# First layer: tokens load first, modulation and down-projections go by pairs of feature tiles, latents' norms applied behind the up-projections

### Which function is being tuned?

```python
mod  = split(silu(c)     @ w_mod[i] + b_mod[i], 6)      # latent tokens; shift and scale are its first two parts
modc = split(silu(c_ctx) @ w_mod[i] + b_mod[i], 6)      # context tokens
z  = modulate(rms_norm(h,  norm1_w), sh1,  sc1)  @ w_in     # modulate(h, shift, scale) = h * (1 + scale) + shift
zc = modulate(rms_norm(hc, norm1_w), csh1, csc1) @ w_in
# MLA branch: z[..., :384] q_down, the next 256 kv_down, the next 32 k_rope
def mla_queries(a, q_norm_w, w_q_up):
    q = to_heads(rms_norm(a[..., :384], q_norm_w) @ w_q_up, 8)
    return q[..., :64], q[..., 64:]                    # nope, rope
def mla_keys(a, kv_norm_w, w_kv_up):
    _, kv_down, k_rope = split_cols(a, A_SPLITS)
    kv = to_heads(rms_norm(kv_down, kv_norm_w) @ w_kv_up, 8)
    return kv[..., :64], k_rope, kv[..., 64:]
# then rope, softmax((q_nope.k_nope + q_rope.k_rope) * 96**-0.5) @ v by heads; in the second layer only latent tokens are queries
```

### Which lines change?

The tokens are loaded right after the constants and the first tile of parameters, and their turned copies are evacuated by VectorE and ScalarE in turn. In the first layer the modulation panels are taken in the order 0, 4, 1, 5, 2, 6, 3, 7, so that two of them give shift and scale of two feature tiles; behind each two comes one weight panel with the rows of these two feature tiles and all 672 down-projection columns. All six down-projection outputs accumulate at once, in banks 0 to 5. In both layers the latents are rounded without their RMS factor (the norm's weight is a per-partition scale), sums of squares are taken token by token, and the factor is multiplied in behind the up-projections: V by a per-token scale in ScalarE's evacuation, `kt` and `qt` by a broadcast row on VectorE. The second layer keeps whole panels, keys first; its norm is one pass shorter. ScalarE no longer evacuates `qt`. Two of the functions that read the new order are left out below, as are GpSimd's waits.

```diff
+        MOD_ORDER = (0, 4, 1, 5, 2, 6, 3, 7) + tuple(range(8, 48))
+        DOWN_TILES = ((QR, P), (QR + P, P), (C_KR - 64, QH), (2 * P, P), (0, P), (P, P))
+        N_DOWN = C_KR + ROPE
...
             if l == 0:
-                mods(8)
-            base["mla", l] = line(full(w, 8, 0, 256), full(w, 8, C_KV, 256), full(w, 8, 256, P),
-                                  full(w, 8, C_KR - 64, QH), full(a["mla_w_q_up"][l], 3, 0, 384),
-                                  full(a["mla_w_q_up"][l], 3, 384, 384), full(a["mla_w_kv_up"][l], 2, 0, D))
+                base["mla", l] = len(sizes)
+                for j in range(4):
+                    mods(2)
+                    line((2 * N_DOWN, lambda it, w=w, j=j: [((N_DOWN * i, 1, N_DOWN), rows(w, 2 * j + i, 1)[:, :, 0:N_DOWN]) for i in range(2)]))
+                line(*up)
+            else:
+                base["mla", l] = line(full(w, 8, C_KV, 256), full(w, 8, C_KR - 64, QH), full(w, 8, 256, P), full(w, 8, 0, 256), *up)
...
+            for j in range(4):
+                mod_rows(2 * j)
+                if j == 1:
+                    pe.wait_ge(*dve_done.at("par"))
+                if j:
+                    open_panel(pe, j - 1)
+                    hi, lo = down_k(2 * j - 2)
+                    for g in range(6):
+                        down_tile(g, 2 * j - 2, hi, lo)
+                mod_sum(2 * j)
+                mod_rows(2 * j + 1)
+                if j:
+                    hi, lo = down_k(2 * j - 1)
+                    for g in range(6):
+                        m = down_tile(g, 2 * j - 1, hi, lo)
+                    m.then_inc(panel_used, 1)
+                mod_sum(2 * j + 1)
...
+                if l == 0:
+                    open_panel(pe, p0 + 3)
+                    k6, k7 = down_k(6), down_k(7)
+                    for g in range(6):
+                        down_tile(g, 6, *k6)
+                        m = down_tile(g, 7, *k7)
...
+                        if g == 3:
+                            kv_norm()
...
+                token_rows("kv")
...
+                v_tile(0)
+                v_tile(1)
+                token_sums("q", (2, 0, 1))
+                pe.wait_ge(*dve_done.at((tg, "kr")))
+                v_tile(2)
+                token_rows("q")
+                v_tile(3)
...
                 dve_rstd(dve, tg, slice(0, T))
-                for k in range(8):
-                    m = dve.tensor_tensor(hn[:, k, :], h[:, k, :], stat[:], ALU.mult)
-                m.then_inc(*dve_done.tick((tg, "scaled")))
-                if l == 0:
-                    for m in range(3, 8):
+                for j in range(4):
+                    for m in (2 * j, 2 * j + 1):
                         mod_rows(m)
                         mod_vectors(m)
...
+                    dve.wait_ge(*dve_done.at(("mod", "vectors", 2 * j + 1)))
+                    factors(2 * j, 2 * j + 2)
+                    scaled(2 * j)
+                    scaled(2 * j + 1)
+                    lo_of(2 * j)
+                    lo_of(2 * j + 1)
+                    split_dve(dve, j)
...
-                    dve.tensor_copy(kt[0:64, hd % 2, :], bank[7][0:64, :]).then_inc(*dve_done.tick((tg, "kt", hd)))
-                    dve.wait_ge(*act_done.at((tg, "q", hd)))
+                    dve.tensor_tensor(kt[0:64, hd % 2, :], bank[7][0:64, :], stat2[0:64, :], ALU.mult).then_inc(*dve_done.tick((tg, "kt", hd)))
+                    dve.tensor_tensor(qt[0:QH, hd % 2, 0:TM], bank[6][0:QH, 0:TM], stat[0:QH, 0:TM], ALU.mult).then_inc(*dve_done.tick((tg, "q", hd)))
+                    dve.wait_ge(*dve_done.at((tg, "q", hd)))
                     dve.wait_ge(*pe_done.at((tg, "rot", hd)))
                     rope(qt[R, hd % 2, 0:S], bank[6][R, 0:S], (tg, "qk", hd))
```

More of the change, by code:

```diff
@@ L714, in _ @@
             pe.wait_ge(*pool_done.at("setup"))
[L715 to L718, removed]
+            pe.wait_ge(*loaded.at("first"))
+            pe.transpose(bank[0][:, 0:P], ptok[:, 0, :], ident).then_inc(*pe_done.tick("par first"))
             def mod_sum(m):
@@ L751, in _ @@
-            end("pe", "load")
+            pe.wait_ge(*loaded_x.at("x"))
+            pe.wait_ge(*dve_done.at("par first"))
+            for g in range(8):
+                half, t = g // 4, g % 4
+                if g >= 4:
+                    pe.wait_ge(*(act_done if g % 2 else dve_done).at(("xT", g - 4)))
+                for k in range(4):
+                    m = pe.transpose(bank[g % 4][:, k * P:(k + 1) * P], xtok[:, t, (4 * half + k) * P:(4 * half + k + 1) * P], ident)
+                m.then_inc(*pe_done.tick(("xT", g)))
@@ new lines, in _, with down_k @@
+            pe.wait_ge(*loaded_p.at("inputs"))
+            for j, n, c0 in ((1, 82, 0), (2, 48, P)):
+                m = pe.transpose(bank[4][:, c0:c0 + n], ptok[0:n, j, :], ident[0:n, 0:n])
+            m.then_inc(*pe_done.tick("par"))
+            pe_sum(pe, ("norm1", 0), 8, 6, slice(0, T))
+            end("pe", "load")
+            def down_k(k):
+                p = k // 2
+                pe.wait_ge(*dve_done.at((("norm1", 0), "lo", k)))
+                return [w_[p % 3][:, N_DOWN * (k % 2):N_DOWN * (k % 2) + N_DOWN] for w_ in (whi, wlo)]
@@ L753, in generic_f @@
+            end("pe", ("norm1", 0))
             def generic_f(l_tag, p, tiles, nk, width, cols, rhs_h, rhs_l, g0, banks=(4, 5, 6, 7), fresh=None):
@@ L892, in _ @@
                 TM = mix_tokens(l)
[L893 to L907, removed]
@@ L908, in _, with token_sums @@
-                pe.wait_ge(*dve_done.at((tg, "lat ready")))
-                for t in range(4):
+                def token_sums(name, ks):
+                    cols, _, _, _, b = latent(l, name)
+                    for n, k in enumerate(ks):
+                        pe.wait_ge(*act_done.at(((tg, name), "sq", k)))
+                    for t in range((cols.stop - cols.start) // P):
+                        for n, k in enumerate(ks):
+                            m = pe.matmul(bank[b][:, t:t + 1], square_of(name, k)[:, P * t:P * t + P], ones[:, 0:1], start=n == 0, stop=n == len(ks) - 1)
+                    m.then_inc(*pe_done.tick(((tg, name), "sums")))
@@ new lines, in token_rows, with kv_norm @@
+                def token_rows(name):
+                    cols, _, _, _, b = latent(l, name)
+                    pe.wait_ge(*dve_done.at(((tg, name), "diag")))
+                    pe.matmul(bank[b][:, cols], ones[:], pr[:, int(name == "q"), cols], start=True, stop=True).then_inc(*pe_done.tick(((tg, name), "rows")))
+                def kv_norm():
+                    if l == 0:
+                        pe.wait_ge(*dve_done.at(("mod", "vectors", 7)))
+                    token_sums("kv", (0, 1))
+                    pe.wait_ge(*dve_done.at((tg, "ev", "kr")))
+                    pe.matmul(bank[2][0:QH, 0:S], const("rot1", QH)[:, 0:QH], kr[0:QH, 0:S], start=True, stop=True
+                              ).then_inc(*pe_done.tick((tg, "krot")))
@@ L1484, in _ @@
             act.wait_ge(*pool_done.at("setup"))
-            act.wait_ge(*dve_done.at("par"))
+            act.wait_ge(*dve_done.at("par first"))
             for v in range(2):
@@ L1488, in _ @@
             m.then_inc(*act_done.tick("silu c"))
+            for g in (1, 3, 5, 7):
+                half, t = g // 4, g % 4
+                act.wait_ge(*pe_done.at(("xT", g)))
+                act.activation(h[:, 4 * half:4 * half + 4, P * t:P * t + P], bank[g % 4].rearrange("p (c n) -> p c n", c=4), ACT.Copy
+                               ).then_inc(*act_done.tick(("xT", g)))
             end("act", "load")
@@ L1558, in _, with hi_of, x_ready @@
                 tg = ("norm1", l)
[L1559 to L1563, removed]
+                TM = mix_tokens(l)
+                OT = TM // P
+                def hi_of(k):
+                    act.wait_ge(*dve_done.at((tg, "t", k)))
+                    for kind, c in KINDS:
+                        m = act.activation(xh[:, k, c], hn[:, k, c], ACT.Identity, bias=mod[:, 2 * l + kind, k:k + 1])
+                    m.then_inc(*act_done.tick((tg, "hi", k)))
+                def x_ready(k):
+                    if k % 4 == 0:
+                        act.wait_ge(*act_done.at(("xT", 3 + k)))
+                        act.wait_ge(*dve_done.at(("xT", 2 + k)))
+                if l:
+                    stage(act, "act", tg, ("ffn", l - 1))
+                act_squares(act, tg, [h[:, k, :] for k in range(8)], slice(0, T), 0, D, 6, (lambda k: None) if l else x_ready)
                 for k in range(8):
[L1565 to L1568, removed]
+                    hi_of(k)
+                    if l == 0 and k % 2:
+                        split_act(act, k // 2)
                 end("act", tg)
@@ L1572, in _ @@
                 p0 = base["mla", l]
[L1573 to L1592, removed]
[L1593 to L1594 removed]
+                def hi_latent(g, name, k):
+                    cols, hi, _, _, _ = latent(l, name)
+                    down_done(act, l, g)
```

(73 more changed lines are left out.)

261 lines of the change are left out of this document (138 added, 123 removed).

### Where does the old version spend its time?

One profiled execution on the slowest core, in us unless ns is written; L12 is line 12 of the kernel. 1 busy time (PEld: TensorE's weight loads), 2 busy tenths in 40 slices (PEclk: granted clock), 3 DMA queues, 4 the chain that ended last, 5 costly groups with the idle time before them and its releaser, 6 DMA issues. The chain is left out here.

```text
span 3167.6 us, 52699 instructions
## 1 busy us (share of the span) xinstructions
PE 2833.4 (89%) x20485; PEld 2510.6 (79%) x20485; DVE 1392.4 (44%) x2401; ACT 1214.5 (38%) x1775; POOL 1117.7 (35%) x456
## 2 busy tenths in 40 slices
PE   5799879799889999688798899899888999988898
PEld 3456667578779999556678899899778989977898
DVE  3444433423343433543544443533564353356533
ACT  1222213333244444332245444444454444444443
POOL 0100102023225555201033445455424545542453
PEclk7889989899989999888899999999899999998999
DMA  6255124523326666301134656466325645632463
GB/s 194 68 173 162 40 37 144 177 76 95 104 89 191 195 190 192 99 14 56 34 97 108 192 153 186 137 194 193 94 79 148 196 147 175 191 101 80 126 193 107
DMA packets 573731, 413.79 MB, mean 131 GB/s; under 512 B 37590, under 2 KB 552348, under 8 KB 573596
## 3 DMA queue, kind: packets, MB, share of 16 engines
q1 hardware_dynamic: 573596, 411.95, 44.0%
HBM read 410.84 MB, written 2.88 MB: 131 GB/s over the span
## 5 line engine op out<-in xcount | busy, mean ns | idle before, releaser
L534 POOL TENSOR_TENSOR wlo<-raw,whi 128x768 fp32r<-128x768 f32 x353 | 1019.7, 2892 | 1702.4 <-ACT whi L525 1695.3
L557 PE MATMUL psum<-xh_n,whi 128*128 128x256 f32 (+1 forms) x3208 | 934.1, 291 | 87.3 <-DVE rtmp L2432 22.0
L558 PE MATMUL psum<-xl_n,whi 128*128 128x256 f32 (+1 forms) x3208 | 916.5, 286 | 0.0
L559 PE MATMUL psum<-xh_n,wlo 128*128 128x256 f32 (+1 forms) x3208 | 915.6, 285 | 0.0
L534 DVE TENSOR_TENSOR wlo<-raw,whi 128x1280 fp32r<-128x1280 f32 x353 | 536.0, 1519 | 672.1 <-ACT whi L525 672.0
L525 ACT ACTIVATE whi<-raw 128x2048 fp32r<-128x2048 f32 x353 | 643.7, 1824 | 467.6 <-PE psum L856 175.3
L557 PEld LDWEIGHTS psum<-xh_n,whi 128*128 128x128 f32 x3208 | 616.3, 192 | 121.3 <-issue 65.4
L558 PEld LDWEIGHTS psum<-xl_n,whi 128*128 128x128 f32 x3208 | 619.2, 193 | 4.9
L559 PEld LDWEIGHTS psum<-xh_n,wlo 128*128 128x128 f32 x3208 | 618.6, 193 | 5.3
L854 PE MATMUL psum<-hidh,whi 128*128 128x256 f32 x1232 | 344.3, 279 | 9.2 <-issue 9.2
L856 PE MATMUL psum<-hidh,wlo 128*128 128x256 f32 x1232 | 344.0, 279 | 0.0
(11 more groups left out here) (319 smaller groups left out, 3769.5 us busy)
## 6 DMA issues: line engine op xcount, KB each, us to landing
raw<-in_ffn_w_in SPq DMA_DIRECT2D x176, 512.0 KB
raw<-in_w_in SPq DMA_DIRECT2D x140, 512.0 KB
raw<-in_w_ffn_in SPq DMA_DIRECT2D x132, 512.0 KB
raw<-in_w_mod SPq DMA_DIRECT2D x96, 512.0 KB
raw<-in_ffn_w_out SPq DMA_DIRECT2D x88, 512.0 KB
raw<-in_w_ffn_out SPq DMA_DIRECT2D x66, 512.0 KB
raw<-in_w_out SPq DMA_DIRECT2D x32, 512.0 KB
raw<-in_w_a_o SPq DMA_DIRECT2D x16, 256.0 KB
```

The costliest lines, as they stand in the source:

```text
L534: eng.tensor_tensor(wlo[slot][:, c0:c1], raw[raw_at[p0] % 3][:, c0:c1], whi[slot][:, c0:c1].bitcast(F32), ALU.subtract).then_inc(sem_, 1)
L557: pe.matmul(dst, sh, mh, start=start and n == 0, stop=False, skip_group_check=True)
L558: pe.matmul(dst, sh, ml, start=False, stop=False, skip_group_check=True)
L559: last = pe.matmul(dst, sl, mh, start=False, stop=n == len(pairs) - 1, skip_group_check=True)
```

### What were the times without the change?

| what | before |
|---|---|
| median of 3 runs | 3169.12 us (3157.54 to 3169.18) |
| the profiled execution: its time, its span | 3169.39 us, 3167.6 us |
| TensorE, VectorE, ScalarE, GpSimd busy, share of the span | 89%, 44%, 38%, 35% |
| granted TensorE clock, mean | 0.942 |
| 0:20, 20:40, 40:60, 60:80 us: TensorE busy | 5.74, 16.91, 9.51, 10.31 us |
| the same stretches: granted clock | 1.00, 1.00, 0.62, 0.53 |
| 80:100, 100:120, 120:140, 140:160 us: TensorE busy | 17.08, 18.09, 7.24, 17.11 us |
| the same stretches: granted clock | 0.83, 1.00, 0.67, 0.82 |
| DMA of 0:20, 20:40, 40:60, 60:80 us | 232, 234, 117, 187 GB/s |
| VectorE, first layer: reciprocal of 128x512 | 3.35 us |
| VectorE: product of three inputs, 128x512; modulation of 128x256; `xl` of 128x512 | 0.75; 0.40; 0.68 us |
| ScalarE: `xh` of 128x512; rounding of a panel of 1152 columns | 0.63; 1.17 us |
| GpSimd: `wlo` of 416 columns | 1.82 us |
| last down-projection matmul of the first layer begins | 115.97 us |

### What happened to the run time?

Faster: a run takes 1.4% less time than it did.

| what | before | changed |
|---|---|---|
| median, runs of the same session | 3164.85 us (4 runs) | 3122.2 us (3119.45 to 3127.44, 4 runs) |
| ratio to the kernel before, 95% interval | 1 | 0.9864 (0.9837 to 0.989) |
| span of the profiled execution | 3167.6 us | 3117.7 us |
| granted TensorE clock, mean of that execution | 0.942 | 0.951 |

The account below looks back on a forecast made before the run. TensorE was taken to bound the kernel, idling behind VectorE and the loads where the change acts. 3169 less 13 (first layer) and 20 (second layer), plus 10 (heads), gave 3146 us, range 3122 to 3165 us.

Parts of the forecast that it names:

- The heads: 16 heads, both layers: TensorE's wait for `qt`, 0.7 us a head, doubles as VectorE makes `kt` then `qt`; 10 us lost.
- The first layer's start: First layer up to the first head: it starts near 134 instead of 147.27 us, 13 us won.
- The second layer: Second layer up to V: first matmul 5 us sooner, chain to V loses 15 more; 20 us won.
- The tokens land about 10 us earlier, so the norm's factor is ready near 35 us.: Start of the first layer: tokens land about 10 us earlier, first norm's factor ready near 35 us.
- The turn of the loop: First layer's new loop: about 6 us chain, 11 to 12 us matmuls, 4.5 us modulation; some 22 us a turn.
- From the last down-projection to the first head: First layer: latents' norms shrink from 22 to about 1 us, 3 us of token sums added; 122 to near 134 us.
- The feared outcome: First layer's loop: turns take 32 us from low clock and slot waits; kernel near 3185 us; slower given 0.07.

### Why was the prediction wrong, and what the main cause is?

The measured gain is 43 us (ratio 0.9864, interval 0.9837 to 0.989); 23 us had been forecast (3146 us), so the direction was right and the size was not; the median lies at the lower edge of the stated 3122 to 3165 us. The main cause of the gain is twofold: the tokens load first, and the latents' norms no longer stand between the down-projections and V. With the norms put back in front the kernel took 3149.1 us with `qt` evacuated by ScalarE as before, and 3147.2 us with `qt` left on VectorE: 27 and 25 us more than the changed one. With the tokens loaded late alone it took 3141.6 us, 19 us more by medians and 14 by the ratios. The pairs, the largest part of the edit, brought nothing: without them the kernel took 3109.2 us, 13 us less. No run takes back the shorter norm of the second layer; its size is read from the traces alone.

Two terms of the forecast's sum failed, of about the same size. The heads were to give back 10 us and gave back nothing. The first layer's start was to win 13 us and won 22.9. The second layer came out as forecast. By the two traces 22.9 us of the first layer, 19.7 of the second and 1.3 of the two attentions make 43.9.

**The heads, forecast to give back 10 us, gave back nothing that can be seen.** The step was *"TensorE's wait for `qt`, 0.7 us a head, doubles: 16 heads by 0.65"*. The wait itself did as forecast: 5.5 to 11.0 us in the first layer and 3.8 to 8.8 in the second, 10.5 in all. What failed is that the whole wait was booked as added time, with the other waits and the matmuls' own time left as they were. Between the first score and the end of each attention, where seven of a layer's eight waits lie, this wait grew by 9.2 us (4.8 to 9.6 and 3.3 to 7.7), but TensorE's idle time of all kinds by 7.0 only (11.9 to 15.2 and 9.1 to 12.7); its wait for ScalarE's evacuation of the turned probabilities (`prt`) fell by 2.9 (2.7 to 1.1 and 3.3 to 2.0). And the same matmuls were busy for 8.2 us less: in the first attention 123.8 instead of 129.8 us, at a granted clock of 0.97 instead of 0.92, in the second 60.2 instead of 62.5, at 0.98 instead of 0.93. So the first got 2.6 us shorter and the second 1.3 us longer.

Why the clock was higher stays open. With the norms in front and only `qt` moved from ScalarE to VectorE, the first attention's matmuls took 123.3 instead of 132.2 us, and the stretch went from 144.0 to 138.3 us in spite of 5.5 us more of waits. In the second attention the same move changed neither the clock (0.94) nor the busy time (62.5 and 62.4 us), and the stretch got 2.2 us longer. The kernel as a whole stayed where it was (3147.2 us against 3149.1). The wait is still worth having back: with `qt` evacuated before `kt` the first attention took 132.4 us, against 135.9 to 139.1 in the five kernels that evacuate `kt` first and `qt` behind it on VectorE, and the kernel 3114.2 us, 8 us less by medians, at the edge of what the intervals part.

**The first layer's start, forecast as 13 us, was 22.9 us.** Up to the first score the account by traces is: the factor of the first norm ready 15.2 us earlier, of which the run with the tokens late took back 11.3; norms behind, 16.0 us (121.7 us from the start of that norm's reciprocal to the first score with the norms in front, 105.7 behind; 119.9, so 14.2 us, with `qt` on VectorE in both); pairs, 8.0 us lost (97.7 us without them). With the 16.0 that makes 23.2, measured 22.9. So close a sum is partly luck, as kernels that do the same work there spread over 2.2 us. In the forecast's own terms, where a turn of the new loop is two modulation panels, the preparation of two feature tiles and their weights, and a burst of 36 down-projection matmuls:

- *"The tokens land about 10 us earlier, so the norm's factor is ready near 35 us."* Their turning on TensorE began at 10.94 instead of 25.09 us, 14 us earlier, and the factor was ready at 30.35, 4.7 us ahead of the forecast. The loads are issued at 2.75 us, where before they stood behind six half panels of modulation weights and were issued at 12.58. The forecast's sum leaves the first burst of down-projections near 44.5 us (an estimate: 122 less three turns of 22 and a last burst of 11.5); it began at 42.36, so some 2 of the 4.7 us came through.
- *The turn of the loop, forecast as 22 us, took 20.0 us,* which is 6 us in three turns. The second turn is 11.1 us of matmuls (forecast 11 to 12), 3.6 of modulation (4.5) and 5.4 of waiting (6). The three turns and a last burst of 12.1 us ended at 114.5 and not at 122 us. That the down-projections would end no sooner than before in spite of an earlier start of 33 us was nearly right: 1.9 us sooner.
- *From the last down-projection to the first head, forecast as 12 us, took 10.0 us* (114.5 to 124.5). That sums and reciprocals run under the last tiles held: V starts 0.3 us behind them. TensorE did V and the first head at a granted clock of 1.00 (114.5 to 131.6 us); before, behind 12.77 us of idling, at 0.82 (138.1 to 153.8 us). With 13.69 us of idling put in front of V in the changed kernel, V to the first score ran at 0.80 and took 3.5 us more.

The start, the turns and the stretch to the head are 2, 6 and 2 us, the 10 us by which this term was too small.

The clock's part in the bursts: a burst begins at the lower level, with 128x512 matmuls every 0.43 us, and goes on at 0.23 us each. "TensorE: Matmul & The Clock Gate" of the Trainium skill, in its section "Wait — 56ns, not 53.3ns?", states 426.7 and 215.7 ns for the levels of 1.2 and 2.4 GHz; the trace agrees with the first, and is 5% above the second. Between 42.4 and 114.5 us the granted clock was 0.82, against 0.87 in the 41.2 us of down-projections before.

**Second layer, forecast as 20 us, was 19.7 us.** From the norm's reciprocal to the first score it took 74.0 us before and 54.4 in the changed kernel. The two parts, forecast as 5 and 15 us, came out close as well. From the reciprocal to the first down-projection, one pass less over the tiles gave 4.5 us (10.7 to 6.3). From there to V it was 14.5 us (48.0 to 33.5). The norms' place is 11.3 us of it: in both kernels with the norms put back this stretch took 44.7 us. The rest, 3.2 us, may come from the keys' tiles of 512 tokens going first, so that work is at hand while VectorE still prepares tiles; no run shows that.

The shorter pass is not free: the scaling now goes by halves of 256 tokens with three inputs, and a tile takes 0.88 us for `hn` and 0.88 for `xl`, where the whole-width subtraction took 0.68. "VectorE: DVE Perf Modes" of the Trainium skill, section "The TRN2 errata — SBUF-src ops pay a fixed extra latency per instruction", gives (N + 151) / 0.96 ns for the addition of two fp32 tensors; an estimate by it is 0.69 us at 512 columns and 0.42 at 256, and the traces show 0.68 to 0.69 and 0.42 for subtractions. So halving an instruction saves less than half of it.

**The feared outcome,** turns of 32 us with a clock that stays low and loads that wait for slots, did not come: the turns took 20 us, the clock of each burst rose within it, and TensorE waited for GpSimd's share of the panel in all four, in the loop never for a load.

### What carries over to other kernels?

Put what starts the longest dependent chain first in the load queue: with 2 MB of tokens back behind 2.7 MB of weights, the first score came 13.5 us later, no less than the tokens' own delay of 12.0 us. A factor that is constant along a product's contraction can be applied behind the product, and then its sums, root and reciprocal run under other matmuls; look for places where TensorE stands still before a product that needs such a factor. Before interleaving a small serial chain with a large product, ask whether the chain of the next turn can run while the product of this one does: here each turn waited for its own chain, and the start with one product behind the whole chain was 8 us shorter. And a wait that grows in a stretch is not yet time lost there: here 9.2 us more of one wait came with 2 us less of other idle time and 8.2 us less of matmul time.

### What did the runs show of the hardware that was not expected?

- The same 937 matmuls of the first attention took from 119.97 to 132.22 us of TensorE's time in eight kernels, with a granted clock from 1.00 to 0.90. Moving one evacuation of 96x512 a head from ScalarE to VectorE went with 9 us of it. It was not an idle stretch ahead of the attention that did it: with 13.69 us of idling there the clock was 0.80 from V to the first score and 0.98 in the attention. In the second attention, 349 matmuls, the same move went with no change (62.5 and 62.4 us); there it was 62.4 to 62.5 us in the three kernels with the norms in front of V, and 60.2 to 61.8 us in the five with the norms behind.
- A stretch of 7185 matmuls, from the first score to the second layer's norm, took 1129.3, 1136.9 and 1139.5 us in three kernels that are the same there (changed, without pairs, tokens late). A difference of 10 us between two kernels can't be read from one run of each. The start repeats better: from the reciprocal of the first norm to V it was 87.8, 88.6 and 88.7 us in three kernels that are the same there (changed, tokens late, `qt` first), and 105.7, 107.9 and 107.4 us to the first score.
- GpSimd takes 2.07 us for 480 columns of a subtraction while VectorE takes 1.06 us for 864 beside it: with 864 of 1344 columns on VectorE the wait of each turn ends with GpSimd.
